# The forget gate's running sums, added to the attention scores as high and low rows of one fp32r operand

### Which function is being tuned?

```python
log_f = jax.nn.log_sigmoid((f_logit + b_f).astype(jnp.float32))
...
c = jnp.cumsum(lf, axis=1).transpose(0, 2, 1)
...
s = jnp.einsum('bhqd,bhkd->bhqk', qi, kp) * scale
s = s + cqi[..., :, None] - c[:, :, None, :]
s = jnp.where(mask, s, NEG)
p = jax.nn.softmax(s, axis=-1)
```

### What was edited?

`cneg` moves from the mask buffer to the last slot of `b_op`, an fp32r tensor, as 40 rows: rows 0 to 7 hold the negated sums rounded to fp32r, rows 32 to 39 the residual, the rows between are zero. `pick`, beside it, is a selector with a one in rows `hd` and `32 + hd` for each head. Both operands are now fp32r, so each addition is one single-pass matmul over 40 rows. VectorE zeroes the rows, computes the residual and builds `pick`: three new operations. Since this storage covers the columns of the layer norm's gain and offset, the four small operations that write those move from the start of the program to 40 and 41 steps into the gate/up stage, behind the last use of `b_op` by the first output product.

```diff
+        ROWS2 = 32 + HEADS
...
-        cneg = masks[H8, sum(KEYS1):sum(KEYS1) + TOK]
+
+        last_slot = b_op[0:ROWS2, KT - 1, :, :].rearrange("p i t -> p (i t)")
+        cneg, pick = last_slot[:, 0:TOK], last_slot[:, TOK:TOK + HEADS]
...
+        AFFINE = GU0 + 40
...
-                    sel = con[H8, hd:hd + 1].to_broadcast([HEADS, P])
+                    sel = pick[:, hd:hd + 1].to_broadcast([ROWS2, P])
                     t_.wait_ge(q_scaled, hd + 1)
                     t_.wait_ge(k_scaled, hd + 1)
-                    t_.wait_ge(forget_step, 10)
+                    t_.wait_ge(forget_step, 11)
+                    t_.wait_ge(rows_zeroed, 1)
+                    t_.wait_ge(pick_ready, 1)
                     for i, (n, o) in enumerate(zip(KEYS1, (0, KEYS1[0]))):
                         t_.e.matmul(bank[:, o:o + n], q[:, hd, i * P:(i + 1) * P], k[:, hd, 0:n], start=True, stop=False)
                         mm = t_.e.matmul(bank[:, o:o + n], sel, cneg[:, 0:n], start=False, stop=True)
...
+                if step == AFFINE:
+                    a.wait_ge(params_landed, 16)
+                    a.wait_ge(tile_done, last_tile["out", 0].n + 1)
+                    for x, name in enumerate(("ln_mix_g", "ln_mix_b")):
+                        a.e.copy(b_op[:, :, 0, SEQ + x], par[:, PARAMS[name]:PARAMS[name] + KT]).then_inc(affine_hi)
...
-            a.wait_ge(params_landed, 16)
-            for x, name in enumerate(("ln_mix_g", "ln_mix_b")):
-                a.e.copy(b_op[:, :, 0, SEQ + x], par[:, PARAMS[name]:PARAMS[name] + KT]).then_inc(affine_hi)
...
+                    v_.e.tensor_scalar(cneg, row[0:ROWS2, :], 0.0, None, ALU.mult).then_inc(rows_zeroed)
...
-                    v_.e.tensor_scalar(cneg, csum, -1.0, None, ALU.mult).then_inc(forget_step)
+                    v_.wait_ge(rows_zeroed, 1)
+                    v_.e.tensor_scalar(cneg[H8, :], csum, -1.0, None, ALU.mult).then_inc(forget_step)
+                    v_.wait_ge(forget_step, 10)
+                    v_.e.scalar_tensor_tensor(cneg[32:ROWS2, :], csum, -1.0, cneg[H8, :].bitcast(F32), ALU.mult,
+                                              ALU.subtract).then_inc(forget_step)
+                    v_.wait_ge(consts_landed, 16)
+                    v_.e.tensor_tensor(pick, ident[0:ROWS2, H8], ident[0:ROWS2, 32:ROWS2], ALU.add).then_inc(pick_ready)
...
+                if step == AFFINE + 1:
+                    for x, name in enumerate(("ln_mix_g", "ln_mix_b")):
+                        v_.wait_ge(params_landed, 16)
+                        v_.wait_ge(affine_hi, x + 1)
+                        v_.e.tensor_tensor(b_op[:, :, 1, SEQ + x], par[:, PARAMS[name]:PARAMS[name] + KT],
+                                           b_op[:, :, 0, SEQ + x].bitcast(F32), ALU.subtract).then_inc(affine_split)
...
-            for x, name in enumerate(("ln_mix_g", "ln_mix_b")):
-                v_.wait_ge(params_landed, 16)
-                v_.wait_ge(affine_hi, x + 1)
-                v_.e.tensor_tensor(b_op[:, :, 1, SEQ + x], par[:, PARAMS[name]:PARAMS[name] + KT],
-                                   b_op[:, :, 0, SEQ + x].bitcast(F32), ALU.subtract).then_inc(affine_split)
```

More of the change, by code:

```diff
@@ L274, in two_blocks @@
         forget_step, c_turned, c_ready = sem("forget_step"), sem("c_turned"), sem("c_ready")
+        rows_zeroed, pick_ready = sem("rows_zeroed"), sem("pick_ready")
         scored, masked, maxed, exped, normed_p = (sem("scored"), sem("masked"), sem("maxed"), sem("exped"),
```

### What did one profiled run look like?

The page is one execution under the profiler, slowest core; times in us unless marked ns, Lnnn a source line. Parts: engine busy times, 40 slices in busy tenths (PEclk is TensorE's granted clock), DMA queues, the critical chain, the costliest instruction groups (busy, mean ns, idle before and its releaser), DMA issues.

```text
span 2488.1 us, 36373 instructions
## 1 busy us (share of the span) xinstructions
PE 2451.6 (99%) x14746; PEld 2170.8 (87%) x14746; DVE 1616.2 (65%) x2466; ACT 1193.4 (48%) x1724; POOL 217.2 (9%) x231
## 2 busy tenths in 40 slices
PE   8999999999999999999999999999999999999997
PEld 8898888888888888888888888888998888888885
DVE  5645577766666665667676756677885665565667
ACT  6444445544444443455554544555454443443544
POOL 0001111000000000001220202033200000000022
PEclk9999999999999999999999999999999999999998
DMA  7554445566665656656555465565565666666563
GB/s 246 171 159 128 124 155 181 183 198 189 191 188 179 196 192 187 187 186 201 186 185 154 143 212 190 182 195 183 162 198 187 187 188 190 188 189 191 181 193 102
DMA packets 125752, 449.60 MB, mean 181 GB/s; under 512 B 13840, under 2 KB 16400, under 8 KB 125584
## 3 DMA queue, kind: packets, MB, share of 16 engines
q1 hardware_dynamic: 125296, 446.91, 57.0%
q10 hardware_dynamic: 288, 0.36, 0.0%
HBM read 445.12 MB, written 2.10 MB: 180 GB/s over the span
## 4 chain that ended last, share of the span: by engine, by line
PE 94%; DVE 3%; ACT 1%; issue 1%; DMA 0%; SPq 0%; POOL 0%; ACTq 0%; DVEq 0%
PE out_bank L582 27%; PE out_bank L578 27%; PE out_bank L581 14%; PE out_bank L579 14%; PE out_bank L585 3%; PE out_bank L586 3%; PE out_bank L587 3%; DVE w_lo L1203 1%; ACT w_hi L812 1%; DMA raw<-in_w_in 0%; PE side_bank L657 0%; PE side_bank L656 0%; PE side_bank L695 0%; PE out_bank L604 0%; PE side_bank L679 0%
## 5 line engine op out<-in xcount | busy, mean ns | idle before, releaser
L1203 DVE TENSOR_TENSOR w_lo<-raw,w_hi 128x1024 fp32r<-128x1024 f32 x839 | 1039.8, 1242 | 634.7 <-ACT w_hi L812 631.5
L812 ACT CAST w_hi<-raw 128x1024 fp32r<-128x1024 f32 x840 | 876.6, 1048 | 958.6 <-PE out_bank L582 873.2
L582 PE MATMUL out_bank<-a_op,w_hi 128*128 128x512 f32 x1984 | 785.1, 396 | 0.0
L578 PE MATMUL out_bank<-a_op,w_hi 128*128 128x512 f32 x1984 | 781.6, 394 | 1.5 <-DVE w_lo L1203 0.8
L581 PE MATMUL out_bank<-a_op,w_lo 128*128 128x256 f32 x1984 | 557.6, 281 | 0.0
L579 PE MATMUL out_bank<-a_op,w_lo 128*128 128x256 f32 x1984 | 550.1, 277 | 0.0
L579 PEld LDWEIGHTS out_bank<-a_op,w_lo 128*128 128x128 f32 x1984 | 372.6, 188 | 83.0
L581 PEld LDWEIGHTS out_bank<-a_op,w_lo 128*128 128x128 f32 x1984 | 371.8, 187 | 83.2
L582 PE MATMUL out_bank<-b_op,w_hi 128*128 128x512 f32 x992 | 392.0, 395 | 0.0
L578 PE MATMUL out_bank<-b_op,w_hi 128*128 128x512 f32 x992 | 391.6, 395 | 0.0
L578 PEld LDWEIGHTS out_bank<-a_op,w_hi 128*128 128x128 f32 x1984 | 373.8, 188 | 4.6 <-DVE w_lo L1203 2.4
(11 more groups left out here) (285 smaller groups left out, 1998.0 us busy)
## 6 DMA issues: line engine op xcount, KB each, us to landing
raw<-in_w_ff SPq DMA_DIRECT2D x256, 512.0 KB, 4.2
raw<-in_w_in SPq DMA_DIRECT2D x223, 512.0 KB, 3.7
raw<-in_w_gu SPq DMA_DIRECT2D x176, 512.0 KB, 4.2
raw<-in_w_down SPq DMA_DIRECT2D x88, 512.0 KB, 4.2
raw<-in_w_out SPq DMA_DIRECT2D x64, 512.0 KB, 4.3
raw<-in_w_ba SPq DMA_DIRECT2D x16, 512.0 KB, 4.2
raw<-in_w_bp SPq DMA_DIRECT2D x16, 512.0 KB, 4.1
out<-h SPq DMA_DIRECT2D x8, 256.0 KB, 2.1
```

Of the source, the lines that this page charges most:

```text
L578: t_.e.matmul(bank[:, :], wh, a_both, start=start, stop=False, skip_group_check=True)
L582: mm = t_.e.matmul(bank[:, :], wh, a_both, start=False, stop=stop, skip_group_check=True)
L812: a.e.copy(w_hi[:, m % SPLIT, :], raw[:, u % RAW, :]).then_inc(hi_split)
L1203: v_.e.tensor_tensor(w_lo[:, m % SPLIT, :], raw[:, u % RAW, :], w_hi[:, m % SPLIT, :].bitcast(F32), ALU.subtract).then_inc(lo_split)
```

### What were the times without the change?

| | |
|---|---|
| time, median of three runs | 2489.11 us (2488.93 to 2490.05) |
| the profiled execution, its own time | 2489.91 us |
| its span in the profile | 2488.1 us |
| TensorE busy | 2451.6 us (99%) |
| VectorE busy | 1616.2 us (65%) |
| ScalarE busy | 1193.4 us (48%) |
| GpSimd busy | 217.2 us (9%) |
| weight queue, share of 16 DMA engines | 57.0% |
| chain that ended last, by engine | PE 94%, DVE 3%, ACT 1%, issue 1% |
| first and last start of the score additions (line 657) | 162.5 and 279.4 us |
| ScalarE at the start, idle after the two layer-norm casts (line 1172) | 0.69 us, until a weight transfer landed |

### What happened to the run time?

The kernel needs nearly the same time, 0.17% less.

The changed kernel takes 2486.16 us (median of 22 runs, 2484.37 to 2488.99) against 2490.75 us before (22 runs, 2488.71 to 2493.36). The ratio is 0.9983, with a 95% interval of 0.9977 to 0.9989: between 2.7 and 5.7 us faster, about 4.2 us. The kernel before, 2489.11 us in its first three runs, stands 1.6 us higher in the larger set.

What follows compares the result with a forecast made beforehand. The prediction took TensorE to bound the kernel where the change acts. From 2489.1 us it took 6.2 us for eight heads' additions and added 0.3 us for VectorE, giving 2483.2 us; it predicted 2483.3 us, range 2481.6 to 2485.8.

Steps and rivals of the forecast that it cites:

- That TensorE is the bound and its time comes off the end: Between 162 and 280 us ScalarE's weight cast waits for matmuls, so TensorE time saved there should shorten the kernel, 6.2 us.
- What the full-precision additions cost: Per head, the two full-precision score additions hold TensorE for 0.44 + 0.65 = 1.09 us, which the change removes.
- What the single-pass additions cost: Per head, two single-pass additions at 0.07 and 0.12 us plus one more mode switch, 0.31 us; saving 0.78 us.
- The 0.3 us for the extra VectorE operations: Three extra VectorE operations where the running sums are negated: about 1 us on VectorE, 0.3 us of it counted as loss.
- The moved layer-norm splits: The layer-norm splits moved to a later place were counted at nothing in either place.
- The rival: Mode alternation inside heads stalls about what additions saved, longer VectorE chain delays a weight residual 1 us: about 2490.5 us; slower, 0.02.
- the case, within 0.2%: Whole kernel's time within 0.2% of before, chance 0.28; faster by over 0.2% had 0.70.

### Why the prediction fell short

The changed kernel is about 4.2 us faster (ratio 0.9983, 0.9977 to 0.9989), because TensorE bounds this stage and the sixteen score additions hold it for 0.57 us per head instead of 1.09 us: eight times 0.52 us. It does not gain more because each addition's operands have 40 rows in a stream of matmuls of 128 rows. Each head has four boundaries, into and out of its two additions, and each costs 0.18 to 0.20 us on average, before and after alike; the weight load there starts together with its matmul and not ahead of it. A head is measured below from its first query-key product to the second matmul of the weight stream behind it. With the operands padded to 128 rows by zeros, in the same single pass, a head took 1.06 us instead of 1.80 us and the kernel 2481.42 us, ratio 0.9963 (0.9949 to 0.9977).

- That TensorE is the bound and its time comes off the end: right. A head lost 2.31 - 1.80 = 0.51 us in the timeline, 4.1 us over eight heads, and the ratio gives 4.2 us. No wait of TensorE for another engine grew between the gate and the end of the attention; the one at the running sums stayed at 2.4 us.
- What the full-precision additions cost, 1.09 us per head: right as a reading. That it was the price of full precision: wrong. With full-precision additions padded to 128 rows a head took 1.52 us instead of 2.31 us, so 0.79 us of the head was the four boundaries. That kernel, which gains nothing from a single pass, took 2485.81 us in one run, within the range of the change itself.
- What the single-pass additions cost, forecast as 0.31 us per head: this is the step that failed. The prediction read the 0.23 us of the matmul behind the second addition as the price of going from full precision to single pass. So it charged 0.12 us per change of mode and took one such charge off that matmul. The additions hold 0.57 us between their starts, and the matmul behind them keeps its 0.23 us although a single-pass addition now runs ahead of it. With single-pass additions of 128 rows it takes 0.12 us, and the whole head of 1.06 us is only about 0.04 us longer than its matmuls priced by their columns (an estimate), although the modes still alternate. The cost belonged to the row count, and it fell on all four boundaries, for which the prediction had no term. Saved were 0.51 us per head, not 0.78: 2.2 us less over eight heads.
- The 0.3 us for the extra VectorE operations: not seen. With all of the change but the additions in full precision the ratio to before was 1.0001 (0.9992 to 1.0010), an interval of some 2 us to either side, which can't settle 0.3 us. The moved layer-norm splits, counted at nothing, are covered by the same run.
- The rival, a stall from alternating modes that eats the gain, and a weight residual that comes 1 us late: neither was seen. Putting both query-key products first and both additions behind them took 0.35 us off a head, which looks like a saved change of mode, but it also removes two of four row boundaries, and padding the rows without touching the order took off 0.74 us. TensorE waited for no weight residual between 60 and 162 us, the stretch behind the longer VectorE chain.
- The time: 2483.3 us was forecast, a drop of 5.8 us from 2489.11 us; the drop of the medians in the larger set is 4.6 us, from 2490.75 us. So the time of 2486.16 us lies outside the range, up to 2485.8 us, by the mis-sized addition and by the level of before together: either alone would have left it inside, at about 2484.5 or 2485.0 us. The 0.17% that were gained lie in the case, within 0.2%, that had a chance of 0.28.

The Trainium skill, in TensorEngine Tiling (Array Packing), section Tiling Modes, lists array tiles of 128, 64 and 32 rows and says that changing the tiling mode drains the engine. The runs fit this: 72 rows beside 128 gave a head of 1.07 us, 40 rows one of 1.80 us, 0.18 to 0.20 us for each boundary. That it is a drain isn't seen directly, only that the weight load no longer starts ahead of its matmul, and row counts between 40 and 72 were not tried.

### What carries over to other kernels?

A small matmul in a dense stream is priced by its boundaries as well as by its columns: look whether its weight load, and the one behind it, start ahead of their matmuls in the timeline. Where they start together and the operands have few rows (8 or 40 here), padding both with zero rows towards the height of their neighbours (72 was enough here) can be worth more than the single pass: in full precision it took 0.79 us off a head, the single pass with 40 rows 0.51 us. Read the cost of a transition from two places that differ in one property only; here one place differed in mode and row count, and the wrong one was charged.

### What did the runs show of the hardware?

A head is, as above, the stretch of two query-key products, two score additions and the first matmul of the weight stream behind them.

- A stationary operand of 40 rows between operands of 128 rows costs 0.18 to 0.20 us at each boundary on average, in either precision (0.74/4 single-pass, 0.79/4 full-precision, 0.35/2 when two of four boundaries were removed). One of 8 rows costs the same in full precision (a head of 2.31 us with 8 and with 40 rows). One of 72 rows costs nothing more than one of 128 (1.07 and 1.06 us per head).
- Between operands of 128 rows a change from full precision to single pass shows no cost at the step into the weight stream: two full-precision matmuls of 144 columns at 0.245 us, two of 272 columns at 0.46 us and 0.12 us for the stream's first matmul make 1.53 us, and the head took 1.52 us.
- Taller is not slower: 128 rows of mostly zeros, in place of 40, took 0.74 us off each head.
